# Attention scores of a group taken from one half of the rows, without a swapped copy of the keys, and two steps of the turn reordered

### What does this kernel compute?

```python
def swa_sink_attention(q, k, v, sinks):
    B, S, _ = q.shape                    # S = 512
    L = ATT_BLOCK                        # 128
    nb = S // L
    G = AT_HEADS // AT_KV_HEADS          # 8 // 2 = 4 query heads to a key head
    qb = q.reshape(B, nb, L, AT_KV_HEADS, G, AT_HEAD_DIM)
    kb = k.reshape(B, nb, L, AT_KV_HEADS, AT_HEAD_DIM)
...
    kk = jnp.concatenate([jnp.pad(kb[:, :-1], pad), kb], axis=2)
...
    s = jnp.einsum('bnqhgd,bnkhd->bnhgqk', qb, kk).astype(jnp.float32) * (AT_HEAD_DIM ** -0.5)
...
def first_block(...):
    for l in range(DEPTH):
        gn = norm_gains[l]
        h = rms_norm(x, gn[0])
        x = x + 0.5 * rms_norm(swiglu(h, w_ffn1_gate[l], w_ffn1_up[l], w_ffn1_down[l]), gn[1])
        h = rms_norm(x, gn[2])
        proj = h @ w_in[l]
...
        x = x + rms_norm(mixed @ w_out[l], gn[3])
...
```

### What was edited?

The loads of the `aq` weights now gather columns so that a tile holds query head `part` of the first group in rows 0 to 63 and query head `4 + part`, of the second group, in rows 64 to 127. All four score matmuls of a step then use one half of the rows with `ak` itself; `ak_other`, its two copies by DMA and their semaphore go. In the turn, `lo_first(1)` and `hi_first(1)` move between the first two updates, and the third block's update and normalization move ahead. GpSimd's `h_forms` no longer waits for `xn_ready`.

```diff
@@ -417,10 +415,17 @@
                     ffn(l, 0)
                     for i, (kind, part) in enumerate(MIX_ORDER):
                         slot_free()
-                        n = P if kind in ("aq", "ak", "av") else 256
-                        first = MIX_COL[kind] + part * n
-                        for e in (1, 0):
-                            half(i % 2, e * 4 * n, w_in[l, :, 4 * e:4 * e + 4, first:first + n], 4, n)
+                        if kind == "aq":
+
+                            for g in range(2):
+                                col = MIX_COL[kind] + (4 * g + part) * 64
+                                sp.dma_start(stage[:, i % 2, 0:1024].rearrange("p (k n) -> p k n", n=P)[:, :, g * 64:g * 64 + 64],
+                                             w_in[l, :, :, col:col + 64]).then_inc(land[i % 2], 16)
+                        else:
+                            n = P if kind in ("ak", "av") else 256
+                            first = MIX_COL[kind] + part * n
+                            for e in (1, 0):
+                                half(i % 2, e * 4 * n, w_in[l, :, 4 * e:4 * e + 4, first:first + n], 4, n)
                     for n in range(4):
                         slot_free()
                         for e, w in enumerate((w_bh, w_ba)):
...
@@ -709,18 +714,16 @@
 
                 n, kv = divmod(h, 2)
                 if h == 0:
-                    pe.wait_ge(ak_land, t.next("ak_land", 32))
                     pe.wait_ge(lev_taken, t.now("lev_taken") + 2)
                 elif h == 1:
                     pe.wait_ge(o_ready, t.now("o_ready") + HG_HEADS)
                 else:
                     pe.wait_ge(at_ready, t.next("at_ready"))
                 w = P if n == 0 else 2 * P
+                r = slice(64 * kv, 64 * kv + 64)
                 for c in range(4):
-                    r = slice(64 * (c % 2), 64 * (c % 2) + 64)
-                    keys = ak if c % 2 == kv else ak_other
-                    last = nc.tensor.matmul(pm[2 * kv + c % 2][:, (c // 2) * 256:(c // 2) * 256 + w],
-                                            aq[r, 2 * kv + c // 2, n * P:(n + 1) * P], keys[r, (n + 1) * P - w:(n + 1) * P], start=True, stop=True)
+                    last = nc.tensor.matmul(pm[2 * kv + c // 2][:, (c % 2) * 256:(c % 2) * 256 + w],
+                                            aq[r, c, n * P:(n + 1) * P], ak[r, (n + 1) * P - w:(n + 1) * P], start=True, stop=True)
                 last.then_inc(sc_done, 1)
 
             def attn_transpose(h):
...
@@ -1145,17 +1148,17 @@
 
                 lo_first(0)
                 update(banks, 0)
+                lo_first(1)
                 update(banks, 1)
                 pre(src, 0)
                 pre(src, 1)
-                lo_first(1)
+                update(banks, 2)
                 split_h(banks, 0, 0, gain)
                 split_h(banks, 0, 1, gain)
-                update(banks, 2)
+                pre(src, 2)
                 update(banks, 3)
                 split_h(banks, 0, 2, gain)
                 split_h(banks, 0, 3, gain)
-                pre(src, 2)
                 pre(src, 3)
                 lo(0)
                 for g in range(4):
...
@@ -1393,7 +1396,7 @@
                 mine, mx, neg, sink = (slice(at + 4 * kv, at + 4 * kv + 4) for at in (0, 0, 8, 16))
                 v.wait_ge(sc_done, t.next("sc_done"))
                 for c in range(4):
-                    ps = pm[2 * kv + c % 2][:, (c // 2) * 256:(c // 2) * 256 + w]
+                    ps = pm[2 * kv + c // 2][:, (c % 2) * 256:(c % 2) * 256 + w]
                     V.scalar_tensor_tensor(out=L[:, 4 * kv + c, 0:w], in0=cst[:, K_DIST + 2 * P - w:K_DIST + 2 * P],
                                            scalar=-2.0 ** -(4 * kv + c + 1.0), in1=ps, op0=ALU.mult, op1=ALU.add)
                 v.drain()
...
@@ -1883,17 +1886,17 @@
 
                 hi_first(0)
                 update(0)
+                hi_first(1)
                 update(1)
                 pre(0)
                 pre(1)
-                hi_first(1)
                 update(2)
                 split_h(banks, 0, 0, gain)
                 split_h(banks, 0, 1, gain)
+                pre(2)
                 update(3)
                 split_h(banks, 0, 2, gain)
                 split_h(banks, 0, 3, gain)
-                pre(2)
                 pre(3)
                 hi(0)
                 for g in range(4):
...
@@ -2058,10 +2060,6 @@
                         s_.wait_ge(unit_done, t.next("unit_done"))
                     else:
                         hi(n % 2)
-                    if kind == "ak":
-                        s_.wait_ge(evac, first_v + evacuated(n + 1, False))
-                        for g in range(2):
-                            A.dma_start(ak_other[64 * g:64 * g + 64], ak[64 * (g ^ 1):64 * (g ^ 1) + 64]).then_inc(ak_land, 16)
                     if kind == "hf":
                         for dst, sign in ((tb, 1.0), (tc, -1.0)):
                             for e in range(2):
...
@@ -2257,11 +2255,10 @@
 
                 G.tensor_tensor(form[i], h_hi[:, ks, cols], h_lo[:, ks, cols], ALU.add).then_inc(wh_ready, 1)
 
-            def h_forms(xn_blocks, bias_rows=False):
+            def h_forms(bias_rows=False):
 
                 _, two, three, four = range(4)
                 g.wait_ge(h_ready, t.at("h_ready", t.n.get("h_ready", 0) + 4))
-                g.wait_ge(xn_ready, t.next("xn_ready", xn_blocks))
                 whole(two, slice(0, 4), slice(0, HT))
                 whole(four, slice(4, 8), slice(0, HT))
                 if bias_rows:
...
@@ -2273,13 +2270,13 @@
 
             for l in range(DEPTH):
                 with t.layers(0, PER1, 1):
-                    h_forms(NB, l == 0)
+                    h_forms(l == 0)
                     g.wait_ge(unit_done, t.at("unit_done", U_FFN + 1))
                     clear_mixer()
                     recurrence()
                     t.next("unit_done", 2 * U_FFN + U_MIX)
                     t.next("h_ready", 8)
-                    h_forms(2 * NB)
+                    h_forms()
             for hd in range(A_HEADS):
                 g.dma_start(rel_copies[hd], bass.AP(rel_rows.tensor, hd * 2 * T, [[0, P], [1, 2 * T]])).then_inc(spread, 16)
                 g.wait_ge(spread, 16 * (hd + 1))
```

More of the change, by code:

```diff
@@ L106 @@
             prod=8 * FAST, copied=8 * FAST, s_ready=2 * FAST, s_split=2 * FAST, split_s=2 * FAST, ah_ready=2 * FAST, tf_ready=8, tf_hi=8, forms_ready=2, wh_ready=6,
-            y0_sq=12, y_park=12, y_done=12, y_sq=12, rt=12, ak_land=32, x_ready=12, rx=12, xn_ready=12, tp_done=24, hh_ready=24, h_ready=24,
+            y0_sq=12, y_park=12, y_done=12, y_sq=12, rt=12, x_ready=12, rx=12, xn_ready=12, tp_done=24, hh_ready=24, h_ready=24,
             bias_ready=3, gp_land=48,
@@ L241, in build_program @@
         gates = f32(53, 16, T)
-        ak_other = r_post[:]
         lev = f32(77, 2 * AHEAD, T)
@@ L348, in build_program @@
         rot_land = sem("rot_land")
-        ak_land = sem("ak_land")
         dup_land = sem("dup_land")
@@ L2048, in mixer @@
             def mixer():
-                first_v = t.now("evac")
                 t.next("evac", MIX_DVE + 4)
```

### Where does the old version spend its time?

The page is one execution under the profiler, slowest core; times in us unless marked ns, Lnnn a source line. Parts: engine busy times, 40 slices in busy tenths (PEclk is TensorE's granted clock), DMA queues, the critical chain, the costliest instruction groups (busy, mean ns, idle before and its releaser), DMA issues.

```text
span 2726.4 us, 44390 instructions
## 1 busy us (share of the span) xinstructions
PE 2689.0 (99%) x17512; PEld 1730.8 (63%) x17512; DVE 1846.8 (68%) x2793; ACT 1323.3 (49%) x2116; POOL 144.2 (5%) x119
## 2 busy tenths in 40 slices
PE   9999999999999999999999999999999999999998
PEld 6886476644688746885476644688646555465554
DVE  6994376656799628994385656799536776457754
ACT  5663365543566425663365543566424544346442
POOL 1000022100100001000021100100000002000020
PEclk9999999999999999999999999999999999999999
DMA  5443322222333333443312222444333222321312
GB/s 166 110 121 109 116 63 70 89 78 70 109 108 108 123 101 93 122 109 116 109 62 70 90 78 85 124 116 115 120 112 101 78 83 72 111 79 62 109 62 85
DMA packets 317434, 266.18 MB, mean 98 GB/s; under 512 B 8908, under 2 KB 280524, under 8 KB 316656
## 3 DMA queue, kind: packets, MB, share of 16 engines
q1 hardware_dynamic: 314416, 254.57, 30.5%
q10 hardware_dynamic: 2272, 7.58, 1.1%
q0 software_dynamic: 608, 2.11, 0.3%
HBM read 257.40 MB, written 4.21 MB: 96 GB/s over the span
## 4 chain that ended last, share of the span: by engine, by line
PE 93%; DVE 4%; ACT 2%; DVEq 1%; issue 0%; DMA 0%; SPq 0%; ACTq 0%; POOL 0%
PE pu L466 14%; PE pu L467 14%; PE pu L468 14%; PE pm L466 6%; PE pm L468 6%; PE pm L467 6%; PE pu L594 6%; PE pu L592 6%; PE pu L593 6%; PE pm L592 2%; PE pm L594 2%; PE pm L593 2%; PE pm L893 2%; PE pm L664 2%; PE pm L880 1%; DVE w_lo L1092 1%
## 5 line engine op out<-in xcount | busy, mean ns | idle before, releaser
L1092 DVE SCALAR_TENSOR_TENSOR w_lo<-stage,w_hi 128x2048 f16<-128x2048 f32 (+1 forms) x156 | 353.0, 2263 | 393.0 <-ACT w_hi L1822 388.7
L1822 ACT ACTIVATE w_hi<-stage 128x2048 f16<-128x2048 f32 (+1 forms) x147 | 273.3, 1859 | 487.6 <-PE pm L468 376.9
L466 PE MATMUL pu<-h_hi,w_hi 128*128 128x512 f16 x912 | 347.6, 381 | 5.9 <-DVE w_lo L1092 5.9
L467 PE MATMUL pu<-h_lo,w_hi 128*128 128x512 f16 x912 | 347.0, 381 | 0.0
L468 PE MATMUL pu<-h_hi,w_lo 128*128 128x512 f16 x912 | 346.7, 380 | 0.0
L466 PE MATMUL pu<-w_hi,arena 128*128 128x512 f16 x512 | 194.0, 379 | 0.0
L467 PE MATMUL pu<-w_lo,arena 128*128 128x512 f16 x512 | 194.0, 379 | 0.0
L468 PE MATMUL pu<-w_hi,arena 128*128 128x512 f16 x512 | 194.0, 379 | 0.0
L466 PE MATMUL pm<-w_hi,arena 128*128 128x512 f16 x512 | 194.0, 379 | 0.0
L467 PE MATMUL pm<-w_lo,arena 128*128 128x512 f16 x512 | 194.0, 379 | 0.0
L468 PE MATMUL pm<-w_hi,arena 128*128 128x512 f16 x512 | 194.0, 379 | 0.0
(11 more groups left out here) (332 smaller groups left out, 6227.6 us busy)
## 6 DMA issues: line engine op xcount, KB each, us to landing
stage<-in_w_in_dram SPq DMA_DIRECT2D x136, 512.0 KB, 4.6
stage<-in_w_ffn_gate_dram SPq DMA_DIRECT2D x88, 512.0 KB, 4.0
stage<-in_w_ffn_up_dram SPq DMA_DIRECT2D x88, 512.0 KB, 5.2
stage<-in_w_ffn_down_dram SPq DMA_DIRECT2D x80, 512.0 KB, 4.0
stage<-in_w_out_dram SPq DMA_DIRECT2D x40, 512.0 KB, 4.2
stage<-in_w_in_dram SPq DMA_DIRECT2D x24, 256.0 KB, 3.2
stage<-in_w_ffn_down_dram SPq DMA_DIRECT2D x16, 256.0 KB, 4.2
stage<-in_w_branch_hgrn_dram SPq DMA_DIRECT2D x8, 512.0 KB, 3.5
```

The costliest lines, as they stand in the source:

```text
L466: nc.tensor.matmul(ps, w1, r_hi, start=first, stop=False)
L467: nc.tensor.matmul(ps, w1, r_lo, start=False, stop=False)
L1092: V.scalar_tensor_tensor(out=w_lo[:, s, 0:n], in0=stage[:, s, 0:n], scalar=WSCALE, in1=w_hi[:, s, 0:n], op0=ALU.mult, op1=ALU.subtract).th ...
L1822: A.activation(w_hi[:, s, 0:n], stage[:, s, 0:n], ACT.Copy, scale=WSCALE).then_inc(hi_split, 1)
```

### What were the times without the change?

| | |
|---|---|
| time, median of 3 runs | 2728.2 us (2727.09 to 2729.69) |
| time of the profiled execution | 2728.2 us |
| its span | 2726.4 us |
| mean granted clock of TensorE | 0.996 |
| TensorE busy | 2689.0 us (99%) |
| VectorE busy | 1846.8 us (68%) |
| ScalarE busy | 1323.3 us (49%) |
| GpSimd busy | 144.2 us (5%) |
| TensorE waits for VectorE's masked probabilities (L1419) | 7.2 us in 6 waits |
| share of TensorE in the chain that ended last | 93% |

### What was expected?

TensorE was taken to bound the kernel, busy 2689.0 of 2726.4 us. The terms 11.8 - 1.5 + 0.9 made about 11 us over 2728.2: 2739 us, range 2732 to 2744.

### Did it help?

The kernel now needs 0.62% more time.

The kernel became slower: 2744.74 us (2743.37 to 2745.96, 4 runs) against 2727.69 us for the kernel before beside it (2727.09 to 2729.69, 4 runs), a ratio of 1.0062 with a 95% interval of 1.005 to 1.0074. That is 17.1 us, 0.7 us above the upper end of the forecast range of 2732 to 2744 us. The direction was forecast, the size was not: 11 us were.

What follows compares the result with a forecast made beforehand.

Steps and rivals of the forecast that it cites:

- the scores: Score matmuls: all four of a head in the same 64 rows run one after another, adding 11.8 us to TensorE.
- counter-case: Score matmuls: paired starts only reflect record keeping, a 64-row pass costs 0.105 us anyway, nothing added; shorter waits bring 2726 us.
- the turns: Six turns of the first block: 2.3 us split against 2.0 us slack, about 0.3 us lost each; 0.9 us in the sum.
- Half is given back by the later steps: Turns of the first block: half of the about 0.3 us lost in each is given back by later steps.
- releases no wait: GpSimd's earlier sums in the turns release no wait that TensorE had; no time in the sum.
- time to catch up: TensorE's softmax waits, 7.2 us in six: VectorE gets more time to catch up, 1.5 us taken back.
- The loads: aq weight loads: twice the pieces of half the length, but no TensorE wait ends on them; at most 1 us.
- the removed copy: Copy of the keys: it ended no wait of TensorE, so its removal gives nothing.

Runs made afterwards that it cites:

- the scores' part alone: Kernel before with gathered aq loads, all four score matmuls of a step in one half of the rows, no swapped copy; 2736.17 us against 2726.58, ratio 1.0037.
- the turns' part: Kernel before with the reordered turn and GpSimd's dropped wait, scores as before; 2734.53 us against 2726.58 us, ratio 1.0024.

### Why was the prediction right in direction and too small?

**The main cause: the scores, 12.0 of 17 us, forecast at 11.8.** The kernel took 2744.74 us, 17.1 us more than before; 11 us more were forecast. Before, the four matmuls of a step alternated between the upper and the lower 64 rows and ran two at a time; after, all four use the same 64 rows and run one after the other. Each of the twelve steps with 256 columns grew from 1.06 to 1.92 us and each of the four with 128 columns by 0.44 us: 12 x 0.86 + 4 x 0.44 = 12.1 us, 12.0 us by the shifts of TensorE's starts. A kernel that differed from the one before only in the half of the rows read, with its loads and the swapped copy kept, took 2738.24 us, 11.7 us more (ratio 1.0045, 1.0028 to 1.0061), and its step with 256 columns took the same 1.92 us. The prediction read this from pairs of passes with equal start times, and that reading held; its counter-case, that the paired starts are only how the records are kept, fell. The Trainium skill, "TensorEngine Tiling (Array Packing)", Tiling Modes, says that tiles operate independently and can load weights and multiply in parallel; the trace agrees, 1.06 us for eight passes in two halves against 1.92 us in one.

**The step that failed: the turns, forecast at 0.9 us, measured at 6.8 us in the profiles.** In a turn, between two stages, the residual is updated and normalized block by block while the next stage's first weights are split into fp16 halves. The prediction set VectorE's 2.3 us for the second weight slot's split, now ahead of the second block's update, against 2.0 us of slack, lost 0.3 us a turn, and had half of it given back. It left out that the split has a first half on ScalarE, for which VectorE waits, and that at the earlier place the weights haven't landed yet. In the turn before layer 2's first feed-forward, before and then after:

```profile
1029.46 0.69 DVE L1115 SCALAR_TENSOR_TENSOR ta<-pu,gp 128x512 f32<-128x512 f32 x1 [0.33 <-ACT sq L1853]
```

```profile
1035.27 1.91 ACT L1835 ACTIVATE arena<-stage 128x2048 f16<-128x2048 f32 x1 [1.36 <-DMA stage<-in_w_ffn_up_dram]
...
1037.21 2.29 DVE L1102 SCALAR_TENSOR_TENSOR arena<-stage,arena 128x2048 f16<-128x2048 f32 x1 [1.38 <-ACT arena L1835]
1039.42 0.68 DVE L1118 SCALAR_TENSOR_TENSOR ta<-pu,gp 128x512 f32<-128x512 f32 x1
```

ScalarE waits 1.36 us for the weights and splits for 1.9 us, and only then does VectorE's half begin. By the starts corrected for TensorE's shift (6.70 us there), the second block's update begins at 1039.42 - 6.70 = 1032.72 us instead of 1029.46, 3.3 us late, against a slack of 2.0 us. The 3.3 us are VectorE's new wait of 1.38 us and 2.2 us for its own half, less the 0.33 us for which it had sat idle there before. In the turn before the first mixer the new wait is 0.71 us and the update 2.6 us late. In the turns ahead of a feed-forward stage ScalarE waits 1.32 to 1.37 us for the weights and TensorE 1.10 to 1.15 us for the block; in the other three it is 0.56 to 0.68 us and 0.34 to 0.46 us. The later the weights, the longer the wait, by nearly the same amount. With nothing but the two splits moved, the kernel took 1.0029 times the one before beside it (1.0019 to 1.0038), TensorE had six such waits, 5.1 us, and the six turns cost 6.4 us.

**"Half is given back by the later steps": nothing was.** In the kernel after, TensorE's delay against the kernel before falls by no more than 0.03 us within a turn, and putting only the splits back brought no gain (2745.53 us against 2744.74 us), because the third block's update then delayed the first low half that TensorE needs. The moves depend on one another: VectorE and ScalarE have about 2 us of slack in a turn, and it is spent once.

**GpSimd: "releases no wait" was right, but its start was not free.** Its sums began earlier in the turns ahead of the feed-forward stages and ran beside VectorE's normalization, which took 2.50 us instead of 0.75. TensorE lost 0.45 us in each of two turns, 0.9 us of the 6.8, and 0.3 us at the first tokens. With GpSimd's wait back the normalization took 0.75 us and these losses were gone. The Trainium skill, "SBUF — State Buffer", Terms, says that VectorE and GpSimd arbitrate for a shared port pair which one holds for a whole instruction while the other blocks; the stretched row agrees with it.

**VectorE's "time to catch up", -1.5 us: didn't come.** TensorE's waits for the softmax are 7.2 us in six waits before, with the rows alone changed, and with GpSimd's wait back in the kernel after. The sixth wait is missing in the profiles of the kernel after (5.9 us in five), of the one with the splits put back (5.9 us) and of the one with the scores' part alone (6.3 us), each time where the clock stood at half speed just before it. A longer score step moves the softmax by as much as it moves TensorE's next work, so the wait stays.

**The loads, "at most 1 us", and the removed copy, nothing: right.** The `aq` loads of 256-byte pieces land with the other 256 KB loads in 3.3 us in the median, 3.2 before; between score steps TensorE's delay is constant in the mixers, and the kernel with the new loads and no copy (2736.17 us) took no longer than the one with the rows alone changed (2738.24 us).

**The sum.** 12.0 and 6.8 us make 18.8 us. In this pair of profiles the start added 1.4 us, 0.3 of them by GpSimd's sums, and the clock, at half speed late in the first mixer for 6.8 us before and 3.4 us after, took 2.7 us off. The start and the clock differ from run to run: all kernels run the same code up to their first tokens, and their delays there lie between -0.04 and +2.2 us. The medians differ by 17.1 us (ratio 1.0062, 1.005 to 1.0074). How much of it the clock has on average stays open. The two parts measured alone, 9.6 and 8.0 us, add up to 17.6 us, but the runs of the turns' part fell into two groups some 4 to 5 us apart, so this sum is no proof to the microsecond. That the total lies only 0.7 us above the range of 2732 to 2744 us says little for the turns: there the forecast had less than a sixth of what came.

### What carries over to other kernels?

Where matmuls contract over 64 rows, alternate the two halves of the rows from one matmul to the next (here the two wrote different PSUM banks; one bank for both was not run). A layout that gives a group one half took 1.92 us instead of 1.06 us on TensorE here, though it spared a copy that ran beside it. Before work is moved forward in an engine's queue, follow every part of it on every engine, and ask whether its input has landed at the new place: waiting there holds up all that stands behind it. Slack in a turn is shared, so a move is priced with the other moves in place and not by itself.

### What did the runs show of the hardware?

- Whole fp32 matmuls of different 64-row halves overlapped, both passes of each: pair by pair they started 0.00 to 0.01 us apart, a pair every 0.21 us for 256 columns. With matmuls on the same half, two passes took 0.43 us.
- VectorE's normalization of 128x1024 fp32 took 2.50 us beside GpSimd's sums and 0.75 us otherwise; its split of 128x2048 took 4.21 us against 2.29 us.
- TensorE's granted clock fell to half speed (1.2 GHz) in some executions and not in others at the same place. Before, it averaged 0.66 over 482.5 to 487.5 us, around a wait of 1.4 us for split weights; in the kernel after with GpSimd's wait back, with the same two waits of 1.4 and 1.5 us for split weights in that mixer, it was 1.00. A fall of 3.4 us moved TensorE by about 1.7 us.

The windows of the two, in this order:

```profile
482.50:487.50 5.00, 4.13 (x12) 1.59 (x13) 4.84 (x9) 4.94 (x8) 2.79 (x2) 0.66 0.64 193
```

```profile
485.00:490.00 5.00, 5.00 (x28) 2.74 (x27) 4.69 (x12) 3.58 (x6) 1.07 (x1) 1.00 0.66 211
```
